# Five modulation chunks of the first mixer summed by TensorE in four row blocks instead of by VectorE

### Which function is being tuned?

```python
cond = jax.nn.silu(c)                          # 1 x 1024
for l in range(2):
    mod = cond @ ada_w[l] + ada_b[l]           # 1024 x 6144 weights: 12 chunks of 512 columns
    sh1, sc1, g1, sh2, sc2, g2 = jnp.split(mod, 6, axis=-1)
    h = rmsnorm(x, norm1_g[l]) * (1 + sc1) + sh1
    mix = heads(h @ w_in[l])                   # mLSTM, FoX, stick-breaking, NSA
    x = x + g1 * (mix @ w_out[l])
    h = rmsnorm(x, norm2_g[l]) * (1 + sc2) + sh2
    x = x + g2 * (swiglu(h) if l == 0 else moe_swiglu(h))
```

### What does the change do?

Chunks 5 to 9 are multiplied by TensorE in slots 4, 6, 12, 14 and 16 (`ada_lanes`): eight matmuls of 128 x 512 with a stationary operand of 32 equal columns, row block k going to the output partitions 32*(k % 4) to 32*(k % 4)+31. ScalarE copies the 128 x 512 result to `acc` (`ada_rows`) and frees the ring slot. In the next slot `ada_reduce` adds the 128 partitions as before; `ada_take` multiplies by 1/32, because each row block stands there 32 times. The rest counts semaphores anew. `reduced(lin)` is the value of `acc_reduced` once chunk lin is reduced; a laned chunk now counts two.

```diff
@@ -84,9 +84,13 @@
 N_B, N_P, N_STICK = count(BKINDS, NH), count(PKINDS, NH), H
 
 
-SUMS_IN_SLOT = (0, 0, 0, 1, 2, 0, 2, 2, 1, 1, 0, 1, 2, 2, 2, 2, 2, 0, 0, 0, 0, 0)
-SUMS = [sum(SUMS_IN_SLOT[:s]) for s in range(NH + 3)]
-assert SUMS[-1] == 5 * KC // 2
+LANES = {4: 5, 6: 6, 12: 7, 14: 8, 16: 9}
+LANED = tuple(LANES.values())
+
+
+def reduced(lin):
+
+    return lin + 1 + sum(c <= lin for c in LANED)
 
 
 def mixer_order(l):
@@ -155,7 +159,6 @@
     dve("k_cmp")
     act("rstd", "k_cmp")
     fill = [(7, 0), (7, 1), (8, 0), (8, 1), (9, 0), (9, 1), (10, 0), (10, 1), (11, 0), (11, 1), (12,), (13,), (14, 0), (14, 1), (15, 0), (15, 1)]
-    last_sum = NH
     for s in range(NH + 2):
         if s == FOX:
             pe("third", s - 2)
@@ -178,6 +181,9 @@
                 act("exp", s)
         if s >= 2 and s != FOX:
             pe("third", s - 2)
+        if l == 0 and s in LANES:
+            pe("ada_lanes", LANES[s])
+            act("ada_rows", LANES[s])
         if s < len(fill):
             proj(fill[s][0], *fill[s][1:])
         if s == 0:
@@ -248,15 +254,8 @@
             dve("mix_cols", 3)
             pe("wout", 1, 1, (2,))
         if l == 0:
-            for n in range(SUMS[s], SUMS[s + 1]):
-                c, k = divmod(n, KC // 2)
-                if c and k == 2:
-                    modulated(4 + c)
-                dve("ada_sum", 5 + c, 2 * k)
-            if SUMS[s] < 5 * KC // 2 == SUMS[s + 1]:
-                last_sum = s
-            if s == last_sum + 1:
-                modulated(9)
+            if s - 1 in LANES:
+                modulated(LANES[s - 1])
     for half, tt in ((0, 0), (1, 0), (0, 1), (1, 1)):
         if l == 1 and (half, tt) == (1, 1):
             pe("raw_T", 0)
@@ -964,6 +963,11 @@
                     do(act.activation(mo[:, :, :], mo[:, :, :], ACT.Tanh, scale=0.5), conv_tanh)
                     act.preload_act_table_set(LOG_EXP)
 
+                def ada_rows(c):
+                    act.wait_ge(acc_reduced, reduced(c) - 1)
+                    act.sem_inc(ring_free[slot_of(AT[(0, "ada", c)])], 1)
+                    do(act.activation(acc[:, c % 2, :], ada_bank(0, c)[:, :], ACT.Copy), acc_ready)
+
                 def compressed_exp():
                     act.wait_ge(cmp_shift, l + 1)
                     do(act.activation(pc[:, :, :, 0:NCMP], pc[:, :, :, 0:NCMP], ACT.Exp), cmp_exp)
@@ -999,7 +1003,7 @@
                     b = ps[(6, 7, 2, 2)[j]]
                     do(act.activation(hT[:, k:k + 2, :], b[:, :].rearrange("p (a n) -> p a n", a=2), ACT.Copy), mixT_act)
 
-                does = {"evac": evac, "gate_ln": gate_logs, "gates_exp": gate_exps, "rstd": rstds, "tanh": tanhs, "cmp_exp": compressed_exp,
+                does = {"evac": evac, "gate_ln": gate_logs, "gates_exp": gate_exps, "rstd": rstds, "tanh": tanhs, "cmp_exp": compressed_exp, "ada_rows": ada_rows,
                         "softplus": softplus, "stick_exp": stick_weights, "exp": head_exps, "mix_cols": mix_columns}
                 for engine, (step, *at) in ORDER[l]:
                     if engine == "act":
@@ -1047,6 +1051,7 @@
             act.wait_ge(vec_seq, 1)
             norm(0, 0)
             relative_bias()
+            do.base[id(acc_ready)] = min(LANED)
             mixer(0)
             norm_tiles(1)
             act.preload_act_table(ACT.Tanh)
@@ -1167,6 +1172,21 @@
                 for k in range(KC // 2, KC):
                     mm(b[:, :], cond[:, k:k + 1].to_broadcast([128, 128]), w[:, k, :], start=k == KC // 2, stop=False)
 
+            def ada_lanes(c):
+
+                i, b = AT[(0, "ada", c)], ada_bank(0, c)
+                loaded(pe, i)
+                if c == 5:
+                    pe.wait_ge(cmp_taken, 1)
+                elif c == 7:
+                    pe.wait_ge(fox_T_evac, 2)
+                pe.wait_ge(mod_evac, c)
+                w = slot_view(i, 512)
+                for k in range(KC):
+                    q = k % 4
+                    last = mm(b[32 * q:32 * q + 32, :], cond[:, k:k + 1].to_broadcast([128, 32]), w[:, k, :], start=k < 4, stop=k >= 4)
+                last.then_inc(acc_reduced, 1)
+
             def ada_reduce(l, c):
 
                 lin = 12 * l + c
@@ -1175,10 +1195,6 @@
                 pe.wait_ge(acc_ready, lin + 1)
                 if lin >= 4:
                     pe.wait_ge(mod_evac, lin)
-                if lin == 5:
-                    pe.wait_ge(cmp_taken, 1)
-                elif lin == 6:
-                    pe.wait_ge(fox_T_evac, 2)
                 b = ada_bank(l, c)
                 if c in (4, 5, 10, 11) or lin < 4:
                     last = mm(b[:, :], ones_all, acc[:, c % 2, :], start=lin >= 4, stop=True)
@@ -1341,7 +1357,7 @@
                     if h == 0:
                         pe.wait_ge(cmp_taken, l + 1)
                         if l == 0:
-                            pe.wait_ge(mod_evac, 6)
+                            pe.wait_ge(mod_evac, 7)
                         else:
                             pe.wait_ge(router_bias_in, 1)
                     else:
@@ -1487,7 +1503,7 @@
                         last = mm(ps[2][:, 0:N_EXP], modc[:, 24 + k:25 + k].to_broadcast([128, 128]), rw[:, k, :], start=k == 0, stop=k == KC - 1)
                     last.then_inc(router_done, 1)
 
-                does = {"router_bias": router_constant, "raw_T": raw_transposes, "tile_T": lambda: tile_transposes(2, 1), "proj": proj, "gate_T": gate_transposes, "bias_T": bias_turn, "ada": lambda c: ada_reduce(l, c), "compress": compress,
+                does = {"router_bias": router_constant, "raw_T": raw_transposes, "tile_T": lambda: tile_transposes(2, 1), "proj": proj, "gate_T": gate_transposes, "bias_T": bias_turn, "ada": lambda c: ada_reduce(l, c), "ada_lanes": ada_lanes, "compress": compress,
                         "nsa_T": nsa_transposes, "kv_T": kv_transposes, "cmp_scores": compressed_scores, "cmp_turn": cmp_turn,
                         "cmp_out": cmp_product, "fox_T": fox_transposes, "first": first, "first_two": first_two, "minima": minima, "second": second, "third": third,
                         "mix_T": mix_transposes, "wout": wout}
@@ -1768,7 +1784,7 @@
                 if k0 == 0:
                     loaded(dve, i)
                     if lin >= 2:
-                        dve.wait_ge(acc_reduced, lin - 1)
+                        dve.wait_ge(acc_reduced, reduced(lin - 2))
                 for k in range(k0, k0 + 2):
                     if k == 0:
                         do(TS(a, w[:, 0, :], cond[:, 0:1], None, ALU.mult))
@@ -1784,13 +1800,13 @@
                 w = slot_view(i, 512)
                 loaded(dve, i)
                 if c >= 2:
-                    dve.wait_ge(acc_reduced, c - 1)
+                    dve.wait_ge(acc_reduced, reduced(c - 2))
                 do(TS(a, w[:, 0, :], cond[:, 0:1], None, ALU.mult))
                 for k in range(1, KC // 2):
                     do(STT(a, w[:, k, :], cond[:, k:k + 1], a, ALU.mult, ALU.add), acc_ready if k == KC // 2 - 1 else None)
 
             def ada_take(l, c):
-                dve.wait_ge(acc_reduced, 12 * l + c + 1)
+                dve.wait_ge(acc_reduced, reduced(12 * l + c))
                 if l == 0 and c < 4:
                     dve.sem_inc(ring_free[slot_of(AT[(l, "ada", c)])], 1)
                 b = ada_bank(l, c)
@@ -1800,13 +1816,18 @@
                     if c == 10:
                         dve.wait_ge(gate2_in, 16 * (l + 1))
                     g = gate[:, c // 6, 512 * (c % 2):512 * (c % 2) + 512]
-                    do(TTop(g, b[:, :], g, ALU.add), mod_evac)
+                    if l == 0 and c in LANED:
+                        do(STT(g, b[:, :], 0.03125, g, ALU.mult, ALU.add), mod_evac)
+                    else:
+                        do(TTop(g, b[:, :], g, ALU.add), mod_evac)
                 elif l == 0 and c < 4:
                     diagonal = wide[:, 0:512].rearrange("p (q n) -> p q n", q=4)
                     eye = ident.rearrange("p (o n) -> p o n", o=1).to_broadcast([128, 4, 128])
                     do(TTop(diagonal, b[:, :].rearrange("p (q n) -> p q n", q=4), eye, ALU.mult), mod_evac)
                     do(V.tensor_reduce(modc[:, 4 * c:4 * c + 4], diagonal, AX.X, ALU.add))
                     do(TTop(modc[:, 4 * c:4 * c + 4], modc[:, 4 * c:4 * c + 4], prm(l, "ada_b")[:, 4 * c:4 * c + 4], ALU.add))
+                elif l == 0 and c in LANED:
+                    do(STT(modc[:, 4 * c:4 * c + 4], b[:, 0:4], 0.03125, prm(l, "ada_b")[:, 4 * c:4 * c + 4], ALU.mult, ALU.add), mod_evac)
                 else:
                     do(TTop(modc[:, 4 * c:4 * c + 4], b[:, 0:4], prm(l, "ada_b")[:, 4 * c:4 * c + 4], ALU.add), mod_evac)
 
@@ -2246,13 +2267,14 @@
                 do(TTop(xs, xs, wide[:, 0:512], ALU.add), x_final if half == 1 else None)
 
             mixer(0)
+            do.base[id(acc_ready)] = len(LANED)
             norm_tile(1)
 
             def modulation(j):
 
                 l, c = ADA_FFN[j]
```

(2 more changed lines are left out.)

### What did one profiled run look like?

How to read it: one execution, slowest core, us unless ns; L and a number is a source line. 1 busy time by engine, 2 the same in 40 slices (tenths; PEclk the granted TensorE clock), 3 DMA queues, 4 the chain that set the end, 5 groups by cost and what they waited for, 6 DMA issues and landing times.

```text
span 1547.9 us, 17255 instructions
## 1 busy us (share of the span) xinstructions
PE 1437.8 (93%) x6928; PEld 703.4 (45%) x6928; DVE 473.4 (31%) x949; ACT 197.7 (13%) x427; POOL 3.4 (0%) x32
## 2 busy tenths in 40 slices
PE   6899899999999999989777898999999999999897
PEld 2576655555544757653222333434234434343332
DVE  4478735345333565352100011101101221100103
ACT  1123223000003142321000000000001000000000
POOL 0000000000000000000000000000000000000000
PEclk9999889999999999979999999999999999999999
DMA  9945525886875333149999999999999999999995
GB/s 344 362 150 210 184 96 203 266 310 232 309 278 184 110 110 109 55 162 355 416 411 401 414 412 412 416 412 416 409 411 399 413 412 416 410 415 413 405 403 204
DMA packets 161218, 481.64 MB, mean 311 GB/s; under 512 B 18504, under 2 KB 36296, under 8 KB 146800
## 3 DMA queue, kind: packets, MB, share of 16 engines
q1 hardware_dynamic: 159688, 478.65, 80.4%
q10 hardware_dynamic: 1448, 1.84, 0.4%
HBM read 479.41 MB, written 1.06 MB: 310 GB/s over the span
## 4 chain that ended last, share of the span: by engine, by line
PE 74%; DMA 15%; DVE 5%; SPq 3%; ACT 1%; issue 1%; DVEq 0%; ACTq 0%
PE bank L1638 22%; PE bank L1674 13%; PE bank L1512 10%; DMA ring<-in_moe_wu 9%; PE bank L1234 6%; PE bank L1530 5%; PE bank L1476 4%; DMA ring<-in_moe_wg 3%; PE bank L1223 2%; DMA ring<-in_moe_wd 2%; DMA ring<-in_ada_w 1%; SPq L817 1%; PE bank L1577 1%; SPq L812 1%; DVE ada_acc L1776 1%; PE bank L1692 1%
## 5 line engine op out<-in xcount | busy, mean ns | idle before, releaser
L1638 PE MATMUL bank<-ring,h_T 128*32 128x512 f32 (+1 forms) x2240 | 300.9, 594 | 46.1 <-DMA ring<-in_moe_wu 36.1
L1674 PE MATMUL bank<-ring,m_qk_T 128*32 128x512 f32 (+2 forms) x1344 | 246.8, 594 | 14.8 <-DMA ring<-in_moe_wd 14.0
L1638 PEld LDWEIGHTS bank<-ring,h_T 128*32 128x32 f32 (+1 forms) x2240 | 92.1, 115 | 238.0 <-issue 236.4
L1638 PE MATMUL bank<-ring,cmp_region 128*128 128x512 f32 x448 | 196.3, 592 | 0.0
L1674 PEld LDWEIGHTS bank<-ring,m_qk_T 128*32 128x32 f32 (+2 forms) x1344 | 87.4, 127 | 169.8 <-issue 168.6
L1512 PE MATMUL bank<-ring,h_T 128*128 128x384 f32 (+1 forms) x448 | 156.8, 503 | 0.7 <-DVE m_s_region L2171 0.7
L1638 PEld LDWEIGHTS bank<-ring,cmp_region 128*128 128x128 f32 x448 | 84.0, 190 | 100.3 <-issue 100.3
L1234 PE MATMUL bank<-ring,h_T 128*128 128x512 f32 (+1 forms) x320 | 116.1, 512 | 0.8 <-ACT wide L923 0.5
L1512 PEld LDWEIGHTS bank<-ring,h_T 128*128 128x128 f32 x448 | 83.2, 190 | 61.3 <-issue 15.5
L2370 DVE SCALAR_TENSOR_TENSOR m_s_region<-m_s_region,bank 128x512 f32<-128x512 f32 x35 | 24.1, 688 | 255.8 <-PE bank L1638 255.8
L1069 ACT ACTIVATE m_qk_T<-bank 128x512 f32<-128x512 f32 x35 | 20.9, 597 | 637.0 <-PE bank L1654 636.3
(11 more groups left out here) (353 smaller groups left out, 1016.7 us busy)
## 6 DMA issues: line engine op xcount, KB each, us to landing
ring<-in_moe_wg SPq DMA_DIRECT2D x112, 1024.0 KB, 20.9
ring<-in_moe_wu SPq DMA_DIRECT2D x112, 1024.0 KB, 18.4
ring<-in_moe_wd SPq DMA_DIRECT2D x112, 1024.0 KB, 19.8
ring<-in_ada_w SPq DMA_DIRECT2D x28, 1024.0 KB, 8.8
ring<-in_ada_w SPq DMA_DIRECT2D x10, 2048.0 KB, 14.2
ring<-in_w_in SPq DMA_DIRECT2D x10, 2048.0 KB, 10.7
ring<-in_ffn_wg SPq DMA_DIRECT2D x6, 1536.0 KB, 10.5
ring<-in_ffn_wu SPq DMA_DIRECT2D x6, 1536.0 KB, 8.9
```

What stands on the lines that cost most here:

```text
L1638: last = mm(b[c0:c1, :], xT[st.team % 2][:, k, c0:c1], w, start=k == 0, stop=k == KC - 1)
L1674: last = mm(ps[half][c0:c1, :], hbT[:, unit, 128 * f + c0:128 * f + c1], w[:, D * (f % 2) + 512 * half:D * (f % 2) + 512 * half + 512], st ...
```

### How long did it take before?

| | before |
|---|---|
| median of 3 runs | 1541.88 us (1541.83 to 1543.37) |
| the profiled execution's own time | 1549.82 us |
| its span | 1547.9 us |
| PE busy | 1437.8 us (93%) |
| DVE busy | 473.4 us (31%) |
| ACT busy | 197.7 us (13%) |
| mean granted TensorE clock | 0.984 |

### What did the forecast say?

VectorE was taken to pace the first mixer between 160 and 190 us, TensorE nearly everything else. Terms -4 - 5 + 5.4 + 0.3 gave about -3.3 us, say -4 with earlier slots: 1537.9 us, between 1531.5 and 1544.0.

### Did it help?

Run time stayed within half a per cent, down by 0.21%.

| | before | after |
|---|---|---|
| median us | 1545.94 (22 runs, 1541.83 to 1552.38) | 1543.14 (22 runs, 1539.93 to 1543.56) |
| ratio | | 0.9979, 95% interval 0.9970 to 0.9988 |
| the profiled execution's own time, us | 1549.82 | 1540.7 |
| its span, us | 1547.9 | 1538.9 |
| mean granted TensorE clock of it | 0.984 | 0.993 |

The kernel is faster by 2.8 us in the medians. The two profiled executions differ by 9.1 us: the traced one of before is among its slowest. So the two traces say where time can go, and not how much goes there as a rule.

A forecast was written before the change was run, and what follows sets the result against it.

The forecast's parts named there:

- What bounds the stage: First mixer, between about 160 and 190 us: VectorE sets the pace; elsewhere there TensorE is busy nearly all the time.
- The gaps, 4 us of 5.7: First mixer, 160 to 186 us: moving VectorE's sums removes 4 us of TensorE's 5.7 us idle in four gaps.
- The clock, 5 us: Behind the 3.01 us gap: nearly 15 us at half clock cost up to 7 us; 5 saved, as it may fall once.
- The matmuls, 5.4 us: TensorE's 40 added matmuls at 134 ns each, 1.1 us a chunk, cost 5.4 us, as good as all on its path.
- The wait in slot 4, 0.3 us: Slot 4 of the first mixer: TensorE waits for VectorE to empty the bank, a cost of 0.3 us.
- The start of the sum: The level before, 1541.88 us, from which about 4 us were taken to forecast 1537.9 us.

### Why the prediction came out as it did

**The main cause.** In the kernel before, VectorE's sums of the late chunks keep TensorE waiting in the head slots of the first mixer, 5.7 us in four gaps, and behind the gaps TensorE's granted clock stays at its lower level of 1.2 GHz for some 20 us. Moving the sums to TensorE ends both: with the sums left out of the kernel before and nothing put in their place, the mixer took 161.7 us instead of 177.1 us, 15.4 us less, TensorE's waits there were 0.9 us, and its clock was 1.00. TensorE's own new matmuls take most of that back: 1.86 us for each of five chunks, 9.3 us. With those matmuls issued twice the program took 1552.3 us instead of 1543.1 us, 9.2 us more. What is left was 6.9 us of the mixer in the two traces and 2.8 us in the medians of 22 runs each (1545.94 to 1543.14 us, ratio 0.9979).

**What bounds the stage: right.** The prediction said that VectorE paces TensorE between 160 and 190 us, and nearly nowhere else. The gaps vanished with the sums (0.9 us left). With a like load put back on VectorE beside the new matmuls, TensorE waited 4.0 us for VectorE, in places where the changed kernel has no wait, and the program took 1551.3 us, against 1546.3 us for the kernel before in the same rounds. These were partly other waits: 2.4 us of them were for VectorE to take modulation values out of a bank. Waits of 0.9 us for VectorE between 95 and 160 us stand before and after alike.

**The gaps, 4 us of 5.7: a little low.** The prediction let 1.7 us of the gaps stand. From 165 us on the changed kernel shows no gap in this stage.

**The clock, 5 us: too low for the execution that was traced.** The prediction read two windows of 10 us (0.78 and 0.50), and left out the windows on both sides, 0.83 and 0.87 (the figure behind the five busy times):

```profile
170.00:180.00 10.00, 8.40 (x42) 7.37 (x43) 9.20 (x18) 1.60 (x6) 0.00 (x0) 0.83 0.75 274
200.00:210.00 10.00, 10.00 (x41) 6.18 (x40) 3.99 (x10) 2.66 (x5) 0.00 (x0) 0.87 0.86 321
```

It also took off 2 us for a fall of the clock that didn't come. About 20 us at half clock can cost up to 10 us, and 15.4 us less 4.8 us of waits (5.7 less 0.9) leaves 10.6 us for it. Equal work in the two traces shows 9.4 us of this directly. One part of the projection took 5.36 us, and with the sums left out 3.67. The matmuls from those behind the 3.01 us gap to the end of the next part took 17.7 us (186.11 to 203.84), and with the sums left out 10.0 us (177.14 to 188.12, less 0.95 us of waits). From the kernel before, and the last row from the run with the sums left out:

```profile
171.34 5.36 PE L1223 MATMUL bank<-h_T,ring 128*128 128x256 f32 x16
...
198.02 5.98 PE L1476 MATMUL bank<-ring,h_T 128*128 128x512 f32 x8
```

```profile
184.63 3.65 PE L1476 MATMUL bank<-ring,h_T 128*128 128x512 f32 x8
```

The trace was also of an execution with a low clock (0.984), and the medians suggest that the saving was smaller in the typical one.

**The matmuls, 5.4 us: the step that failed.** The prediction divided the busy time of TensorE's 32-column matmuls by their count in the page, 300.9 us by 2240, and took 134 ns as the price of one matmul. The count is of records, and a float32 matmul leaves two: the 40 new matmuls are 80 records. The price per record was good (16 x 134 ns = 2.1 us a chunk, measured 1.92); the number of them was not, and the term was 9.3 us instead of 5.4. A group of eight matmuls in the program's text that stands as x16 in the trace would have shown it. With 9.3 us in its place, the prediction's own sum is about zero and the forecast would have been "no change". That four of these matmuls share the array is stated by the Trainium skill, "TensorEngine Tiling (Array Packing)", Tiling Modes (128x32: four tiles) and Key Properties (tiles run in parallel); the trace agrees: 16 records of 592 ns pass in 1.92 us, where eight records of 128x512 on the whole array took 3.65 us. The same section says that a change of the tiling mode drains the engine. With only the first four matmuls of each chunk issued, they took 1.06 us, where the next four add 0.86 us, so such a cost at the start of a chunk is at most about 0.2 us here.

**The wait in slot 4, 0.3 us: not there.** The prediction added it because VectorE first has to empty the bank. The trace shows no wait of TensorE at the new matmuls of chunk 5.

**The start of the sum.** The prediction took 4 us off 1541.88 us, the median of three runs. The median over 22 runs of the same kernel is 1545.94 us. As a ratio the forecast (0.9974) lies within the measured interval (0.9970 to 0.9988); as a time it lies 5.2 us under the measured one, and set against the 22 runs it promised 8.0 us where 2.8 us came. That the ratio was near is luck and no merit of the terms: the savings were too small by some 6 us in the traced execution and the cost by some 4 us, and the gain in the medians is less than that in the traces.

**Why the medians differ by less than the traces.** The 44 executions of the kernel before whose clock is on record have mean clocks from 0.984 to 0.992 and times from 1540.5 to 1549.2 us, the 22 of the changed kernel 0.990 to 0.993 and 1539.9 to 1543.6 us. At an equal clock of 0.99 straight lines through both give 1543.6 us, and the eight executions of before with 0.99 or more took 1540.5 to 1543.1 us: against those there is nothing to win. The new matmuls cost more (9.3 us) than the gaps held (5.7 us), so the net gain has to come from the lower clock lasting for less time. This is argued from sums and from a relation over 66 executions, and not from an experiment; and by the same sums the changed kernel should be the slower one at an equal clock, which the lines don't show. No execution of before with a clock of 0.99 or more was traced, so it stays open whether in those the gaps are shorter too. It stays open as well whether the added matmuls help to hold the clock once gaps exist: with the load put back on VectorE beside them the clock was at half for 6.8 us, but with a longest gap of 1.8 us and in one trace only, and without any added matmul the clock held too.

**Were the early chunks needed?** Chunks 5 and 6 are the two of the five whose matmuls stand in slots 4 and 6, where VectorE hardly held TensorE up, and their matmuls cost 3.7 us. With these two left to VectorE, packed into slots 3 to 6, the program took 1545.2 us, ratio 1.0001 to before: the packing brought 3.7 us of new waits for VectorE and ScalarE, and a clock of 0.94 from 130 to 160 us. Their old spread over slots 3 to 12 wasn't tried together with the late chunks on TensorE.

### What carries over to other kernels?

Before a price per instruction is read from a profile, count how many records one operation of the program leaves; in float32 a matmul is two. A gap of TensorE costs more than its length where the granted clock stays down behind it, so relieving a stage can pay even at the price of more matmuls, but what the clock gives back differs from one execution to the next and has to be read from many times, not from the one that was traced. Three runs of a kernel whose executions spread over 10 us do not fix its level: forecast the difference, and keep the level's spread in the range.

### What did the runs show of the hardware?

The clock fell behind short gaps. Before the 5.36 us that eight matmuls of a projection took from 171.3 us in the first trace of the kernel before (3.67 us at full clock) TensorE had been idle 0.93 and 0.80 us; the fall that lasted for some 17 us up to about 203 us began within the gap of 3.01 us (clock 0.82 in 185 to 186 us, the first matmul behind the gap at 186.1 us), and in a second trace of the same kernel one of some 14 us followed a gap of 2.83 us.

One gap of 0.74 us, ahead of a head's logits, stands in the first mixer of all eight traces (the kernel before twice, the changed kernel, and five variants of them). Behind it the clock stayed at 1.00 in six of them. It fell in two, for 3.4 us at half clock each: 0.83 in 160 to 170 us with the new matmuls issued twice, and 0.89 and 0.94 in 150 to 170 us in the second trace of before. So a gap of this size may or may not bring the clock down. The length of a stretch at half clock (3.4 to 17 us) isn't set by the gaps' length alone: the same pair of gaps (0.93 and 0.80 us, 0.92 and 0.81 us) went with 3.4 us of it in the first trace of before and with 6.8 us in the second.
